# The first RMSNorm of a hybrid decoder step computed on channel-major x, with scale weights in eight pieces and the first GLU units taken chunk by chunk

## The chip, the cores and the metric

The kernel runs on the 8 cores of one Trainium2 chip. Every core works on its own sequence and no core waits for another. The metric is the device time of one execution on the slowest core, in microseconds. A core has TensorE (matmul), VectorE, ScalarE, GpSimd and SyncE; VectorE is DVE in the profile, ScalarE ACT, GpSimd POOL, SyncE SP. Each runs its own list of instructions in order, and they wait for one another only through semaphores. SyncE, ScalarE and GpSimd issue the transfers.

## The reference

One layer of a decoder: a mixer sub-layer (gMLP branch and conformer convolution branch, merged by gates), a SwiGLU FFN, a final RMSNorm. A core has 2176 tokens (one prompt of 2048 and 16 running sequences of 8) of width 1024. What matters here is the beginning:

```
mod = silu(c) @ w_ada + b_ada
sh1, sc1, gt1, sh2, sc2, gt2 = split(mod, 6)
h = rmsnorm(x, g_norm1) * (1.0 + sc1) + sh1
...
proj = h @ w_in + b_in
z, glu_in, gates = split(proj, [2 * W_A, 2 * W_A + 2 * W_B])
ga, gb = split(glu_in, 2)
glu = ga * sigmoid(gb)
cv, new_buf = causal_depthwise_conv(glu, conv_buf, conv_w, conv_b)
```

## The kernel before

**Layout.** Almost everything is channel-major: 128 channels in the partitions, tokens along the free dimension, 8 chunks (`KC`) of 128 channels. `hT` is the modulated, normed x in bfloat16, chunks by tokens. Tokens are cut into five blocks, `BLK`: 512, 512, 384, 384, 384; the last block ends with the 128 sample tokens, whose shift and scale are their own for each sequence.

**The first norm.** x comes token-major (`xc`), 17 tiles of 128 tokens, 512 KB each, into a ring of eight (`XIN`). ScalarE squares a tile with a running sum, GpSimd makes the reciprocal root by two small operations, VectorE rescales the tile (`XN`), and TensorE turns it with 8 transposes through PSUM (`turn_half`, `turn_sample`). VectorE takes the even chunks out of PSUM and ScalarE the odd ones, each with scale and shift (`modulate`), into `hT`. The tables `N1_AT` and `N1_TURN` say after which GLU unit each tile is rescaled and each block turned. Shift and scale of block 0 come from `ada_panel`: 8 MB of float32 weights (`wada`, cast to bfloat16 on the way) in four transfers on GpSimd's queue, shift first, all eight chunks of it, then scale.

**The GLU loop.** 40 units, one for each pair of chunk j (of 8) and block st (of 5). A unit is 8 products for gb and 8 for ga, each into a bank of its own; two pairs of banks, used in turn, so unit n waits for the sigmoid and the GLU step of unit n - 2. ScalarE takes the sigmoid (`SIG`), VectorE multiplies (`glu`) into the staging tile `STG`. Weights come as panels of 512 KB (bfloat16) through a ring of eight (`load(n)`, GpSimd's queue); panels 2p and 2p + 1 serve chunks 2p and 2p + 1. Units 0 to 19 go over chunks 0 to 3 block by block, the others over chunks 4 to 7.

**The convolution.** When a chunk has all its blocks, ScalarE stores the staging tile to memory (`stage`, `xg`), and SyncE fetches it in another order (`fetch`, `X16`, lines of 288 bytes). A conv round is 48 products on one group of 64 channels with tap matrices that `spread` makes on VectorE and ScalarE; rounds 2j and 2j + 1 need chunk j. Eight rounds stand in the GLU loop at the units in `CONV_G`, eight between the tiles of the v rows, which follow the GLU loop and begin with L483. From there on come the u units, two branches, the output projection and the FFN.

**Waits** are written out as `wait_ge(semaphore, count)`. In the program's order on an engine nothing passes a waiting instruction.

## Time and profile before

| | us |
|---|---|
| median of 3 runs | 1184.54 |
| all runs | 1184.28, 1184.54, 1211.55 |
| profiled execution, its own time | 1183.88 |
| its span on the slowest core | 1182.8 |
| spans of the eight cores | 1179.2 to 1182.8 |
| TensorE busy | 1127.2 |
| VectorE, ScalarE, GpSimd busy | 558.4, 389.2, 216.4 |

The span runs from the first to the last instruction of a core. Busy time is the time in which an engine had a compute instruction running; a matmul that waits in the pipeline counts as busy too. Durations in the rows below are of this one execution.

### The profile page before, as it was taken

To read this page: it belongs to the slowest core of one execution; us is meant where nothing else is said; L and a number is where in the kernel's file an instruction comes from. 1 tells how busy PE (TensorE), PEld (TensorE's weight loads), DVE (VectorE), ACT (ScalarE), POOL (GpSimd) and SP (SyncE) were. 2 spreads that over 40 slices of the span, in tenths; PEclk is the share of its full clock that TensorE was granted. 3 is DMA by queue.
4 is the path that set the end of the run, shared out by engine and by line. 5 is a ranking of instruction groups with operands and counts; after the bars stand their busy time and mean duration, and the time that the engine had idled before them with its cause. 6 is when DMAs were issued, how large, how long until landed. Compare 5 with 4: busy or idle time off the path is not lost.

```text
span 1182.8 us, 20053 instructions; the slowest of 8 cores (1179.2 to 1182.8 us)
## 1 busy us (share of the span) xinstructions
PE 1127.2 (95%) x7182; PEld 634.1 (54%) x7182; DVE 558.4 (47%) x1057; ACT 389.2 (33%) x640; POOL 216.4 (18%) x305
## 2 busy tenths in 40 slices
PE   0689999999999999999999999999999999999996
PEld 0456557555555555555554545555555555555455
DVE  1346556587883555344445865222233222222498
ACT  2344246443333555822124763111000111111333
POOL 2113100222664000011106610100000000000443
PEclk9889999999999999999999999999999999999998
DMA  9974792600522211255565041711223221111034
GB/s 183 225 199 71 154 215 55 159 21 21 102 52 36 37 36 37 52 158 99 100 131 157 1 73 31 120 26 25 35 49 52 51 36 26 25 25 25 1 143 161
DMA packets 44441, 94.79 MB, mean 80 GB/s; under 512 B 21524, under 2 KB 24852, under 8 KB 43032
## 3 DMA queue, kind: packets, MB, share of 16 engines
q0 software_dynamic: 14112, 51.39, 26.1%
q1 hardware_dynamic: 26488, 36.09, 10.0%
...
q14 instruction: 37, 0.30, 0.1%
...
## 4 chain that ended last, share of the span: by engine, by line
PE 87%; DMA 7%; DVE 3%; issue 2%; ACT 1%; POOL 0%; SPq 0%; DVEq 0%; ACTq 0%; POOLq 0%
PE ps L363 79%; PE ps L488 5%; DMA W<-wp 3%; PE ps L360 2%; DMA x<-xg 2%; DMA xg<-stg 1%; DMA xin<-xc 1%; PE ps L483 1%; DVE x1b L922 1%; DVE xm L919 0%; DVE stg L922 0%; ACT h L719 0%; POOL adaw L1360 0%; DVE ps L1227 0%; DVE bt L922 0%
## 5 line engine op out<-in xcount | busy, mean ns | idle before, releaser
L363 PE MATMUL ps<-hT,W 128*128 128x384 bf16 (+1 forms) x1600 | 322.1, 351 | 4.8 <-DVE hT L925 2.1
L363 PE MATMUL ps<-h,W 128*128 128x384 bf16 (+1 forms) x1760 | 325.0, 347 | 0.8 <-DVE act L919 0.8
L363 PEld LDWEIGHTS ps<-h,W 128*128 128x128 bf16 x1760 | 171.7, 98 | 152.1 <-issue 1.8
L363 PEld LDWEIGHTS ps<-hT,W 128*128 128x128 bf16 x1600 | 154.3, 99 | 134.2 <-issue 13.2
L919 DVE TENSOR_TENSOR act<-ps,sg 128x384 bf16<-128x384 f32 (+1 forms) x110 | 67.1, 611 | 234.1 <-PE ps L363 230.7
L1319 POOL DMA_DIRECT2D W<-wp x90 | 48.6, 546 | 696.1 <-PE ps L363 673.2
L719 ACT ACTIVATE sg<-ps 128x384 f32<-128x384 f32 (+1 forms) x110 | 58.5, 532 | 323.9 <-PE ps L363 323.6
L363 PE MATMUL ps<-act,W 128*128 128x384 bf16 (+3 forms) x968 | 163.1, 331 | 0.0
L363 PEld LDWEIGHTS ps<-act,W 128*128 128x128 bf16 x968 | 91.1, 98 | 72.8 <-issue 2.0
L922 DVE SCALAR_TENSOR_TENSOR x1b<-ps,modT,x1b 128x512 f32<-128x512 f32 (+3 forms) x128 | 77.4, 607 | 92.5 <-PE ps L363 92.2
L719 ACT ACTIVATE sgt<-ps,vecT 128x384 bf16<-128x384 f32 (+1 forms) x80 | 49.3, 622 | 151.1 <-PE ps L363 119.3
L363 PE MATMUL ps<-nB,W 128*128 128x384 bf16 (+1 forms) x320 | 65.4, 347 | 0.0
L363 PE MATMUL ps<-S,W 128*128 128x384 bf16 (+1 forms) x320 | 65.4, 347 | 0.0
L922 DVE SCALAR_TENSOR_TENSOR stg<-ps,vecT,sig 128x512 bf16<-128x512 f32 (+3 forms) x48 | 40.8, 864 | 51.6 <-PE ps L363 41.0
L488 PE MATMUL ps<-W,hT 128*128 128x512 bf16 x272 | 64.3, 379 | 0.0
L922 DVE SCALAR_TENSOR_TENSOR SA<-ps,vecT,sgt 128x384 bf16<-128x384 f32 (+1 forms) x40 | 26.8, 670 | 72.1 <-PE ps L363 40.2
L363 PE MATMUL ps<-SA,W 128*128 128x384 bf16 (+1 forms) x320 | 59.6, 347 | 0.0
L922 DVE SCALAR_TENSOR_TENSOR ps<-ps,vecT,sgt 128x384 f32<-128x384 f32 (+1 forms) x40 | 27.1, 679 | 65.9 <-PE ps L363 59.1
L360 PE MATMUL ps<-ident,xn 128*128 128x128 f32 x136 | 21.6, 319 | 35.3 <-DVE xn L966 33.2
L719 ACT ACTIVATE tw<-taps,mask 128x384 bf16<-128x384 bf16 x80 | 42.2, 602 | 25.8 <-PE ps L363 25.8
L363 PEld LDWEIGHTS ps<-SA,W 128*128 128x128 bf16 x320 | 31.3, 98 | 28.7 <-issue 1.6
L363 PEld LDWEIGHTS ps<-nB,W 128*128 128x128 bf16 x320 | 31.3, 98 | 27.5
...
## 6 DMA issues: line engine op xcount, KB each, us to landing
...
xg<-stg ACTq DMA_DIRECT2D x8, 576.0 KB, 10.9
x<-xg SPq DMA_DIRECT2D x8, 576.0 KB, 10.1
x1b<-xt SPq DMA_DIRECT2D x3, 1536.0 KB, 18.3
adaw<-wada POOLq DMA_DIRECT2D x4, 1024.0 KB, 24.9
...
```

The source lines that it names most:

```text
L360: return e.transpose(out, in_, ident32)
L363: return e.matmul(out, lhsT=lhsT, rhs=rhs, start=k == 0, stop=k == last)
L483: e.matmul(o_, lhsT=SEL, rhs=BR[:, h * 512:(h + 1) * 512], start=True, stop=False)
L488: ins = e.matmul(o_, lhsT=hT[:, k, tt * 128:(tt + 1) * 128], rhs=wide(n)[:, k % 4, :], start=False, stop=k == KC - 1)
L719: return e.activation(out=out, in_=in_, func=func, **kw)
L919: return e.tensor_tensor(out=out, in0=in0, in1=in1, op=op)
L922: return e.scalar_tensor_tensor(out=out, in0=in0, scalar=scalar, in1=in1, op0=op0, op1=op1)
L1319: e.dma_start(out=dst, in_=wp[n][:, 0:w]).then_inc(d_w[n % NRING], 16)
```

## The change

x is read channel-major only (`xt`), block by block, into `XS`: blocks 0 and 1 in four pieces of two chunks, the others in two pieces of four. ScalarE squares each chunk; the sum over channels is a product with a matrix of ones, which leaves it in all partitions of a bank: for blocks 0 and 1 one product for each of the eight squares (`norm1_squares`), for the others GpSimd adds the squares first and one product follows (`add_norm1`, `norm1_sum`). ScalarE takes the root in the bank, VectorE the reciprocal (`recip1`), then VectorE multiplies each chunk by it in place (`scale1`), and ScalarE (block 1: VectorE) applies scale and shift into `hT`. There are no transposes.

The shift and scale weights come in eight transfers of 512 KB (as bfloat16), each with shift and scale of one chunk, and `shift_scale` makes both for a chunk when its piece is in. Units 0 and 1 (block 0) and the gb half of units 2 and 3 (block 1) run chunk by chunk as chunks of `hT` become ready. The units are reordered: 0 to 15 go over all eight chunks for blocks 0 and 1, 16 to 27 over chunks 0 to 3 for blocks 2 to 4, 28 to 39 over chunks 4 to 7. The conv rounds stand at units 32 to 39, the stagings at the units in `STAGE_AT`; history (`XH`), bias rows and panels 4 to 7 move as well. The `+` lines below are those of the new program; removed helpers are those of the section above.

```diff
-N1_AT = {2: (4, 5, 6, 7), 3: (8,), 4: (9,), 5: (10,), 6: (11,), 7: (12,), 8: (13,), 9: (14,), 10: (15,), 11: (16,)}
-N1_TURN = {2: (1, 0), 3: (1, 1), 5: (2, 0), 6: (2, 1), 9: (3, 0), 10: (3, 1), 13: (4, 0), 14: (4, 1)}
+N1_SQUARE = {2: (8, 9), 3: (11, 12), 4: (15, 16)}
+N1_SUM = {2: 11, 3: 14, 4: 18}
+N1_ROOT = {2: 12, 3: 15, 4: 19}
+N1_SCALE = {13: (2, 0, 4), 14: (2, 4, 8), 16: (3, 0, 3), 17: (3, 3, 6), 18: (3, 6, 8), 20: (4, 0, 3), 21: (4, 3, 6), 22: (4, 6, 8)}
+N1_SAMPLE = 22
+N1_BANK = (7, 6, 4, 5, 6)
+N1_COUNT = (8, 16, 17, 18, 19)
...
-CONV_G = {28: 0, 30: 1, 32: 2, 33: 3, 34: 4, 35: 5, 36: 6, 37: 7}
+CONV_G = {32 + i: i for i in range(8)}
+STAGE_AT = {26: 0, 27: 1, 28: 2, 29: 3, 34: 4, 35: 5}
...
-    if n < 4 * NST:
-        return n % 4, n // 4
-    pair, st, j = unit(n)
-    return j, st
+    if n < 16:
+        pair, r = divmod(n, 4)
+        return 2 * pair + r % 2, r // 2
+    if n < 28:
+        st, j = divmod(n - 16, 4)
+        return j, 2 + st
+    pair, r = divmod(n - 28, 6)
+    return 4 + 2 * pair + r % 2, 2 + r // 2
+def glu_banks(n):
+    return {2: (5, 4), 3: (7, 6)}.get(n, (2 * (n % 2) + 1, 2 * (n % 2)))
+def glu_before(n):
+    return n - 4 if n < 6 else n - 2
...
+    XS = [at(f"xs{b}", [128, KC, BLK[b][1]], F32, OFF_RD + (0, 16384, 32768, 0, 16384)[b]) for b in range(NST)]
+    SQ1 = [at(f"sqx{i}", [128, 512], F32, OFF_S + i * 2048) for i in range(4)]
+    AC1 = [at(f"acx{i}", [128, 512], F32, OFF_S + 8192 + i * 2048) for i in range(2)]
...
+        def shift_scale(c):
+            e.wait_ge(d_ada[c], 16)
+            if c >= 1:
+                e.wait_ge(v_mod, c)
...
+            ins.then_inc(pe_ad, 1)
+        def norm1_squares(b):
+            for c in range(KC):
+                e.wait_ge(a_sq1, KC * b + c + 1)
+                mm(bank(N1_BANK[b]), ones32, SQ1[c % 4], c, KC - 1).then_inc(pe_ss1, 1)
+        def norm1_sum(b):
+            w = BLK[b][1]
+            e.wait_ge(p_ac1, 7 * (b - 1))
+            e.wait_ge(a_sig, 4)
+            e.wait_ge(v_glu, 4)
+            mm(bank(N1_BANK[b])[:, 0:w], ones32, AC1[b % 2][:, 0:w], 0, 0).then_inc(pe_ss1, 1)
+        def first_products(c):
+            e.wait_ge(a_h, c + 1)
+            for n in range(2):
+                for panel, bk, landed in ((N_GLU, glu_banks(n)[0], pe_gb), (N_GLU + 1, glu_banks(n)[1], pe_ga)):
+                    if c == 0 and n == 0:
+                        e.wait_ge(d_w[panel], 16)
+                    ins = mm(bank(bk), cols(panel)[:, c, n * 128:(n + 1) * 128], hT[:, c, 0:512], c, KC - 1)
+                    if c == KC - 1:
+                        ins.then_inc(landed, 1)
+        def second_products(c):
+            e.wait_ge(v_h, c + 1)
+            for n in (2, 3):
+                ins = mm(bank(glu_banks(n)[0]), cols(N_GLU)[:, c, (n - 2) * 128:(n - 1) * 128], hT[:, c, 512:1024], c, KC - 1)
+                if c == KC - 1:
+                    ins.then_inc(pe_gb, 1)
+        e.wait_ge(v_one, 1)
+        norm1_squares(0)
+        shift_scale(0)
+        norm1_squares(1)
+        shift_scale(1)
+        shift_scale(2)
+        for c in range(3, KC):
+            if c == KC - 1:
+                second_products(5)
+            shift_scale(c)
+            for k in {3: (0, 1, 2), 4: (3,), 5: (4,), 6: (5,), 7: (6,)}[c]:
+                first_products(k)
+            for k in {5: (0, 1, 2), 6: (3, 4), 7: (6,)}.get(c, ()):
+                second_products(k)
+        first_products(7)
+        second_products(7)
+        for n in (2, 3):
+            if n == 2:
+                e.wait_ge(v_mod, KC)
+                e.wait_ge(v_xr, 16)
+            for k in range(KC):
+                ins = mm(bank(glu_banks(n)[1]), cols(N_GLU + 1)[:, k, (n - 2) * 128:(n - 1) * 128], hT[:, k, 512:1024], k, KC - 1)
+            ins.then_inc(pe_ga, 1)
...
-            if 0 < n < 4 * NST and n % 4 == 0:
+            if j == 0:
                 e.wait_ge(v_h, H_AT[st][0])
                 e.wait_ge(a_h, H_AT[st][1])
-            for panel, bk, landed in ((N_GLU + 2 * pair, 2 * (n % 2) + 1, pe_gb), (N_GLU + 2 * pair + 1, 2 * (n % 2), pe_ga)):
+            bb, ba = glu_banks(n)
+            for panel, bk, landed in ((N_GLU + 2 * pair, bb, pe_gb), (N_GLU + 2 * pair + 1, ba, pe_ga)):
                 if st == 0:
                     e.wait_ge(d_w[panel % NRING], d_w_at(panel))
-                if n >= 2 and bk % 2 == 1:
-                    e.wait_ge(a_sig, n - 1)
-                elif n >= 2:
-                    e.wait_ge(v_glu, n - 1)
+                e.wait_ge(a_sig if bk % 2 == 1 else v_glu, glu_before(n) + 1)
                 for k in range(KC):
-                    if n == 0 and bk == 1:
-                        e.wait_ge((v_h, a_h)[k % 2], k // 2 + 1)
                     ins = mm(bank(bk)[:, 0:w], cols(panel)[:, k, (j % 2) * 128:(j % 2 + 1) * 128], hT[:, k, t0:t0 + w], k, KC - 1)
                 ins.then_inc(landed, 1)
-            if n == 12:
-                turn_sample()
-            if n in N1_TURN:
-                turn_half(*N1_TURN[n])
+            for b in range(2, NST):
+                if n == N1_SUM[b]:
+                    norm1_sum(b)
...
+        def square(b, c):
+            n = KC // len(d_xs[b])
+            i = KC * b + c
+            w = BLK[b][1]
+            if c % n == 0:
+                e.wait_ge(d_xs[b][c // n], 16)
+            if 4 <= i < 20:
+                e.wait_ge(pe_ss1, i - 3)
+            elif i >= 20:
+                bb, cc = divmod(i - 4, KC)
+                e.wait_ge(p_ac1, 7 * (bb - 2) + max(cc, 1))
+            act(SQ1[i % 4][:, 0:w], XS[b][:, c, :], AF.Square).then_inc(a_sq1, 1)
+        def root1(b):
+            e.wait_ge(pe_ss1, N1_COUNT[b])
+            rr = bank(N1_BANK[b])[:, 0:BLK[b][1]]
+            act(rr, rr, AF.Sqrt, bias=epsT[:, 0:1], scale=1.0 / D).then_inc(a_rt1, 1)
+        def modulate(b, c):
+            l0, w = BLK[b][0], BLK[b][1] if b < NST - 1 else 256
+            e.wait_ge(v_xr, KC * b + c + 1)
+            if b == 0:
+                e.wait_ge(v_mod, c + 1)
+            act(hT[:, c, l0:l0 + w], XS[b][:, c, 0:w], AF.Identity, bias=modc(M_SH1, c), scale=modc(M_G1, c)).then_inc(a_h, 1)
+        e.wait_ge(v_const, 2)
+        for b in range(2):
+            for c in range(KC):
+                square(b, c)
+            root1(b)
+        for c in range(KC):
+            modulate(0, c)
...
-            for tt in N1_AT.get(n, ()):
-                square(tt)
+            for b in range(2, NST):
+                if n == N1_ROOT[b]:
+                    root1(b)
             e.wait_ge(pe_gb, n + 1)
...
-            act(SIG[n % 2][:, 0:w], bank(2 * (n % 2) + 1)[:, 0:w], AF.Sigmoid, bias=vcol(j, R_BIN + 3)).then_inc(a_sig, 1)
-            if n in N1_TURN:
-                modulate_half(*N1_TURN[n])
+            act(SIG[n % 2][:, 0:w], bank(glu_banks(n)[0])[:, 0:w], AF.Sigmoid, bias=vcol(j, R_BIN + 3)).then_inc(a_sig, 1)
+            for b in range(2, NST):
+                if n in N1_SQUARE[b]:
+                    for c in range(4):
+                        square(b, 4 * N1_SQUARE[b].index(n) + c)
+            if n in N1_SCALE:
+                b, c0, c1 = N1_SCALE[n]
+                for c in range(c0, c1):
+                    modulate(b, c)
+            if n in STAGE_AT:
+                stage(STAGE_AT[n])
...
+        def shift_scale(c):
+            e.wait_ge(pe_ad, c + 1)
+            pm = bank(4)[:, 34 * c:34 * c + 34]
+            e.tensor_scalar(out=modT[:, c, :], in0=pm[:, 0:17], scalar1=vcol(c, R_BADA), scalar2=None, op0=ALU.add)
+            ts(modT[:, 8 + c, :], pm[:, 17:34], scb[:, c:c + 1], vcol(c, R_G1), ALU.add, ALU.mult).then_inc(v_mod, 1)
+        def recip1(b):
+            w = BLK[b][1]
+            rr = bank(N1_BANK[b])[:, 0:w]
+            e.wait_ge(a_rt1, b + 1)
+            e.reciprocal(out=rr, in_=rr).then_inc(v_r1, 1)
+        def scale1(b, c):
+            if c == 0:
+                e.wait_ge(v_r1, b + 1)
+            x = XS[b][:, c, :]
+            tt_(x, bank(N1_BANK[b])[:, 0:BLK[b][1]], x, ALU.mult).then_inc(v_xr, 1)
+        def modulate(b, c):
+            l0, w = BLK[b]
+            e.wait_ge(v_xr, KC * b + c + 1)
+            e.wait_ge(v_mod, c + 1)
+            ts(hT[:, c, l0:l0 + w], XS[b][:, c, :], modc(M_G1, c), modc(M_SH1, c), ALU.mult, ALU.add).then_inc(v_h, 1)
...
+        recip1(0)
+        for c in range(4):
+            scale1(0, c)
+        shift_scale(0)
+        for c in range(4, KC):
+            scale1(0, c)
+        shift_scale(1)
+        shift_scale(2)
+        recip1(1)
+        shift_scale(3)
+        for c in range(4):
+            scale1(1, c)
+        shift_scale(4)
+        for c in range(4, KC):
+            scale1(1, c)
+        shift_scale(5)
+        for c in range(6):
+            modulate(1, c)
+        for c in (6, 7):
+            shift_scale(c)
+            modulate(1, c)
         for n in range(NG):
-            for tt in N1_AT.get(n, ()):
-                xn(tt)
             glu(n)
-            if n == 15:
+            if n == 24:
                 bias_rows()
-            if n == 12:
-                e.wait_ge(pe_tr1, 9)
-                modulate_tile(hT[:, :, 2048:2176], PS3[2], M_G1, M_SH1, 16).then_inc(v_h, 1)
-            if n in N1_TURN:
-                modulate_half(*N1_TURN[n])
-            if n in (26, 27):
-                spread(n - 26)
+            for b in range(2, NST):
+                if n == N1_ROOT[b]:
+                    recip1(b)
+            if n in N1_SCALE:
+                b, c0, c1 = N1_SCALE[n]
+                for c in range(c0, c1):
+                    scale1(b, c)
+            if n == N1_SAMPLE:
+                e.wait_ge(v_xr, 40)
+                modulate_tile(hT[:, :, 2048:2176], XS[4][:, :, 256:384], M_G1, M_SH1, 16).then_inc(v_h, 1)
+            if n in (29, 30):
+                spread(n - 29)
...
+        def add_norm1(b):
+            w = BLK[b][1]
+            ac = AC1[b % 2][:, 0:w]
+            for c in range(1, KC):
+                e.wait_ge(a_sq1, KC * b + c + 1)
+                if c == 1:
+                    if b == 4:
+                        e.wait_ge(pe_ss1, N1_COUNT[2])
+                    first = SQ1[KC * b % 4][:, 0:w]
+                else:
+                    e.wait_ge(p_ac1, 7 * (b - 2) + c - 1)
+                    first = ac
+                e.tensor_tensor(out=ac, in0=first, in1=SQ1[(KC * b + c) % 4][:, 0:w], op=ALU.add).then_inc(p_ac1, 1)
+        load(0)
+        load(1)
+        for c in range(KC):
+            e.dma_start(out=ADAW[:, c, :], in_=wada[:, c, :]).then_inc(d_ada[c], 16)
+        load(2)
+        load(3)
...
+        for n in range(4, 8):
+            load(n)
+        add_norm1(2)
+        add_norm1(3)
+        e.wait_ge(a_h, 16)
+        e.dma_start(out=XH, in_=hist).then_inc(d_hist, 16)
+        add_norm1(4)
...
+        def piece(b, i):
+            n = KC // len(d_xs[b])
+            l0, w = x_col(b) + n * i * BLK[b][1], BLK[b][1]
+            e.dma_start(out=XS[b][:, n * i:n * i + n, :].rearrange("p k t -> p (k t)"), in_=xt[:, l0:l0 + n * w]).then_inc(d_xs[b][i], 16)
+        piece(0, 0)
+        piece(0, 2)
+        for i in range(4):
+            piece(1, i)
+        e.wait_ge(d_w[3], 16)
+        for b in range(2, NST):
+            if b == 3:
+                e.wait_ge(a_h, 8)
+            elif b == 4:
+                e.wait_ge(v_h, 8)
+            for i in range(2):
+                piece(b, i)
...
+        for j in range(0, KC, 2):
             gf_store(j)
+            gf_store(j + 1)
+            if j < 6:
+                fetch(j)
+                fetch(j + 1)
...
+    wada = np.stack([np.concatenate([col(w_ada, c * 128, 128), col(w_ada, D + c * 128, 128)], axis=2).reshape(128, 2048) for c in range(KC)], axis=1)
```

## Rows read from the trace of the kernel before

**Rows 1.** The page, part 1: busy us (share) xinstructions.

```profile
PE 1127.2 (95%) x7182; PEld 634.1 (54%) x7182; DVE 558.4 (47%) x1057; ACT 389.2 (33%) x640; POOL 216.4 (18%) x305
```

**Rows 2.** The chain of waits, 0 to 330 us: start us, us, what.

```profile
82.47 3.45 PE ps L363 x16
...
97.20 2.60 PE ps L363 x16
...
125.36 11.29 DMA xg<-stg
...
157.72 50.12 PE ps L363 x560
```

**Rows 3.** Timeline of TensorE: start us, us, what, count [idle before <-releaser].

```profile
41.38 12.65 PE L363 MATMUL ps<-hT,W 128*128 128x512 bf16 x48
...
72.41 8.75 PE L363 MATMUL ps<-hT,W 128*128 128x512 bf16 x32 [2.10 <-DVE hT L925]
...
183.09 2.77 PE L363 MATMUL ps<-hT,W 128*128 128x384 bf16 x16
...
187.94 2.77 PE L363 MATMUL ps<-hT,W 128*128 128x384 bf16 x16
```

**Rows 4.** Timeline of ScalarE, 17 to 26 us.

```profile
17.45 1.06 ACT L719 ACTIVATE sqj<-xin 128x1024 bf16<-128x1024 f32 x1 [7.96 <-DMA xin<-xc]
...
25.53 1.06 ACT L719 ACTIVATE sqj<-xin 128x1024 bf16<-128x1024 f32 x1 [6.94 <-DMA xin<-xc]
```

**Rows 5.** Timeline of GpSimd at 3 us: its DMA issues.

```profile
3.09 1.64 POOL L1360 DMA_DIRECT2D adaw<-wada  x3 [0.15 <-issue]
```

**Rows 6.** DMA issues at 3.1 us: KB each, us to landing.

```profile
adaw<-wada POOLq DMA_DIRECT2D x1, 1024.0 KB, 22.1
```

**Rows 7.** Groups of ScalarE by form: busy us, mean ns | idle before.

```profile
L719 ACT ACT_TABLE_LOAD x29 | 37.2, 1283 | 16.6 <-DMA vecT<-vecs 7.9 <-PE ps L488 4.6 <-PE ps L363 3.7
...
L719 ACT ACTIVATE sig<-ps,vecT 128x384 bf16<-128x384 f32 x24 | 13.8, 574 | 23.5 <-PE ps L363 18.5 <-DVE gf L922 2.7 <-DVE stg L922 2.3
...
L719 ACT ACTIVATE sig<-ps,vecT 128x512 bf16<-128x512 f32 x16 | 10.9, 682 | 21.4 <-PE ps L363 21.4
...
L719 ACT ACTIVATE sq<-x1b 128x512 f32<-128x512 f32 x16 | 10.1, 630 | 19.7 <-DVE x1b L922 19.7
...
L719 ACT ACTIVATE ps<-ps,epsT 128x384 f32<-128x384 f32 x5 | 2.7, 538 | 0.0
```

**Rows 8.** Groups of VectorE's instructions by form.

```profile
L922 DVE SCALAR_TENSOR_TENSOR stg<-ps,vecT,sig 128x512 bf16<-128x512 f32 x16 | 18.2, 1138 | 28.5 <-PE ps L363 28.5
...
L922 DVE SCALAR_TENSOR_TENSOR stg<-ps,vecT,sig 128x384 bf16<-128x384 f32 x16 | 14.5, 905 | 15.9 <-PE ps L363 9.8 <-ACT sig L719 6.1
...
L919 DVE TENSOR_TENSOR xm<-ps,x1b 128x384 f32<-128x384 f32 x24 | 12.3, 547 | 0.0
...
L925 DVE TENSOR_SCALAR nB<-vr,mv,rstd 128x1024 bf16<-128x1024 f32 x15 | 11.9, 796 | 1.4 <-DMA gf<-gf 1.4
...
L919 DVE TENSOR_TENSOR xm<-ps,x1b 128x512 f32<-128x512 f32 x16 | 10.9, 678 | 0.0
...
L1227 DVE RECIPROCAL ps<-ps 128x192 f32<-128x192 f32 x6 | 7.7, 1329 | 0.0
...
L1227 DVE RECIPROCAL ps<-ps 128x256 f32<-128x256 f32 x4 | 7.0, 1752 | 0.0
...
L922 DVE SCALAR_TENSOR_TENSOR BR<-brt,negm,brf 2x1024 bf16<-2x1024 bf16 x2 | 2.5, 1272 | 0.2
```

**Rows 9.** One stretch: busy us (count) by engine, clock, DMA share, GB/s.

```profile
72.00:76.00 4.00, 3.59 (x10) 1.37 (x11) 0.80 (x2) 1.34 (x3) 0.74 (x2) 0.63 1.43 299
```

**Rows 10.** Timeline of SyncE at 51 us.

```profile
51.15 0.30 SPq L1467 DMA_DIRECT2D brf<-rows  x1
```

**Rows 11.** Groups of GpSimd's instructions by form.

```profile
L1445 POOL TENSOR_TENSOR ac<-ac,sq 128x384 f32<-128x384 f32 x18 | 18.0, 1000 | 6.8 <-ACT sq L719 5.9
```

**Rows 12.** Timeline of ScalarE in the FFN at 691 us.

```profile
691.74 1.89 ACT L719 ACTIVATE h<-xm,modT 128x384 bf16<-128x384 f32 x3
```

231 lines of the change are left out of this document (61 added, 170 removed).

## The prediction

> **What bounds the kernel now.** I read the busy shares first: TensorE 95% of the span, VectorE 47%, ScalarE 33% [rows 1]. So the program is as long as TensorE's work plus the few stretches in which TensorE waits, and the chain of waits [rows 2] shows where: almost all before 208 us, where transfers stand in it. A unit of the GLU loop is 3.45 us for 512 columns and 2.60 us for 384 [rows 2], and one unit with one conv round is 187.94 - 183.09 = 4.85 us [rows 3]. So 16 x 3.45 + 24 x 2.60 + 8 x 2.25 = 117.6 + 18.0 = 135.6 us of work lies between the first GLU product at 41.38 [rows 3] and the v rows, which start at 157.72 + 50.12 = 207.84 [rows 2]. That stretch is 166.5 us long; 31 us of it are transposes, waits and slow clock, and 41.4 us lie before it. From the v rows on both programs do the same work, so I forecast one number: when the v rows start. The profiled execution took 1183.88 us for a span of 1182.8; the median of the runs is 1184.54, which is the same within 0.7.
>
> **The start: when are units 0 to 3 done?** Removed: all 136 transposes, the token-major x and its rescaling. Added: 40 squares, two times eight ones-products, roots, reciprocals, 40 scalings. The new order makes block 1 of x part of the start: ScalarE squares block 1 and takes its root before it modulates a single chunk of block 0, TensorE's ones-products of block 1 stand ahead of scale piece 1, and VectorE's scalings of block 1 stand ahead of its steps on scale pieces 4 to 7. So the date is set by the landing of block 1. SyncE's queue brings two pieces of block 0 and all four of block 1, beside GpSimd's queue. In the trace ScalarE's squares of SyncE's two x tiles started at 17.45 and 25.53, each as its tile landed [rows 4], and the second scale transfer landed at 3.09 + 22.1 = 25.2 [rows 5, 6]. In those 8 us one x tile (0.5 MB) and one scale transfer (2 MB as float32) passed: 2.5 MB in 8 us, and 4 to 1 for GpSimd. GpSimd's lines were 16 KB per partition against 4 KB; now they are 8 KB against 4 KB. I take 2 to 1: a piece of x then costs 1.5 MB x 3.2 = 4.8 us. Counted from 11.4 us, when ScalarE's two pieces are in, with a first part already moved: 15.0, 19.8, 24.6, 29.4, 34.2, 39.0. At 4 to 1 it is 8 us for each: 17.4 + 5 x 8 = 57. At 1 to 1 it is 3.2 each: 31. From 39.0 on the path is serial: two squares (0.63 each [rows 7]), a product and a root 2 us, the steps on pieces 1 and 2 another 1 us, reciprocal of 512 columns 3.4 (two halves of 1.75 [rows 8]), eight scalings of 0.68 = 5.4, five small steps with their TensorE halves 3, eight modulations at half of the 0.80 that 1024 elements take [rows 8] = 3.4 with the waits for pieces 6 and 7, then the last products: 6 of chunk 7 and 16 that are left, 22 x 0.216 = 4.8. Sum 39 + 24.3 = 63.3, and 1.7 for a slow clock: after a wait of 2.1 us 32 products took 8.75 us instead of 6.9 [rows 3], at a granted clock of 0.63, a mean over 1.2 and 2.4 GHz [rows 9]. **Units 0 to 3 end at 65.** Scale piece 7 (about 50 us by bytes: before, panel 3 had landed and with it 14 MB were in when SyncE went on at 51.15 [rows 10]; up to piece 7 it is 14 MB again) is not what comes last, and panels 2 and 3 (2 MB more, 57) are hidden too. If they and piece 7 came last, units 0 to 3 would end at 58, so the bounds are 58 and 65 + 18 = 83.
>
> The Trainium skill (DMA: Bandwidth & Descriptors, "Queues, rings and completion order") says that each DMA engine takes turns between queues packet by packet. If the packets on both sides were equal this would be the 1 to 1 case, 7 us earlier; the rows show 4 to 1 at their sizes, so I keep it as a rival.
>
> **Units 4 to 11** need nothing late: 8 x 3.45 = 27.6. **Unit 11 ends at 92.6.** Costed at nothing here: panels 4 to 7 and block 2 (3.5 MB after 58 us, in by 70; needed at 79), the squares of block 2 on ScalarE (0.69 + 4 x 0.63 = 3.2 at most of 3.45 per unit [rows 7]), GpSimd's seven adds of 1.0 [rows 11] within two units. Had block 2 no cover, ScalarE would hold sigmoid 9 behind it. Behind ScalarE's waits for these squares stand the sigmoids, and behind those TensorE's banks; behind GpSimd's adds stand the history and the tap panels, which are not due before unit 32. The renumbered waits, the ones and the identity in places of their own and the earlier zeroing of the staging tiles are done long before anyone asks for them.
>
> **Blocks 2 to 4: a serial chain takes the place of the turns.** In the new loops ScalarE does sigmoid n, then the modulations of that unit's chunks, then sigmoid n + 1; each modulation waits for a scaling on VectorE, which stands behind GLU n on VectorE, which waits for sigmoid n. TensorE can be two units ahead at most (two pairs of banks). So a unit with three chunks costs 0.57 + 0.90 + 0.55 + 2.1 = 4.1 us [rows 7, 8] where TensorE needs 2.60 (the 2.1 are three modulations: 1.89 in a row [rows 12], and 0.2 for the steps from engine to engine); and with four chunks of a 512 unit 0.69 + 1.14 + 0.55 + 2.8 = 5.2 against 3.45. Before each block there is a root with its table and the sigmoid's table again, 1.28 + 0.54 + 1.28 [rows 7], and a reciprocal of 2 x 1.33 = 2.6 [rows 8] between two GLU steps. Block by block, from the end of the one to the end of the next:
> - block 2, from the end of unit 11: sum and squares 1.1, root 1.8, sigmoid 12 with table 2.0, GLU 1.1, reciprocal 2.6, GLU 13 1.1, then 3.4, 0.7, 1.1, 3.4 = 18.3. TensorE needs 15.3 for units 12 to 15 and two sums. Late by 3.
> - block 3: root 1.8, sigmoid 15 2.0, GLU 1.1, reciprocal 2.6, then for units 16 to 18 0.9 + 2.7, 0.6 + 0.9 + 2.7, 0.6 + 0.9 + 2.0 = 18.8. TensorE needs 11.1. Late by 7.7.
> - block 4: the same with narrower chunks, and the sample tile's two operations over 1024 elements (2.7, from four of 0.68 [rows 8]) = 20. TensorE needs 10.4. Late by 9.6.
>
> **Unit 24 starts at 92.6 + 57 = 149.6,** 20 us later than TensorE's own work. What speaks for it in the trace: in the FFN the modulations of the second norm stand one unit after their scalings, and three of them go through in 1.89 us at 691.74 with no wait ahead of them [rows 12]; here they stand in the unit of their scalings.
>
> The Trainium skill (ScalarE: Activation LUTs, "What ACT_TABLE_LOAD costs") gives 1.28 us for the load and 1.38 us more for a drain at every switch. The trace agrees with the 1.28 but shows no drain that is paid beside it. By the page six switches would cost 8 us more, and the time would be 1200.
>
> **Unit 24 to the v rows.** 16 x 2.60 = 41.6 and 18.0 for eight conv rounds. The bias rows, moved behind unit 24, keep VectorE for 4.5 us (two of 1.27 [rows 8] and two casts of nearly that); with two units of lead 1.3 us of it are left over. The slow clock after the last wait: 1.8, as above. Then the data of conv round 0. Before, staging at 125.36 led to round 0 at 157.72, 32 us [rows 2], 11.3 of them for the staging itself, with a long backlog (taps, history, panel 11, four stagings, four fetches), and 31 us of units covered it. Now the staging stands at unit 26, some 7 us after unit 24 starts, and round 0 comes after unit 32, 18 us after it. The history goes earlier, and one fetch starts after one staging, so I take 10 + 10 us: 21 with the issue, 3 us of wait. Bounds: 0, and the 32 us of before, which leaves 14.
>
> The panels for the v rows (12 and 13 after unit 33, 16 after the fifth tap spread) have 19 us until they are needed, four units and four conv rounds; nothing for them, and what of that time runs out is TensorE waiting at the first v row.
>
> **Sum:** 149.6 + 41.6 + 18.0 + 1.3 + 1.8 + 3 = 215.3 against 207.8: 7.5 us later. 1183.9 + 7.5 = **1191 us**, 0.6% above before. The start gives back: without the chain of blocks 2 to 4 the change would win 13 us.
>
> **Rivals.**
> - *The chain hides* (TensorE stays ahead because the steps overlap more than I count): 20 us less, 1171; with an even share of x as well 1164. For it: neither engine is heavily loaded [rows 1]. Against: all the links are waits on each other, not load.
> - *Even shares for x*: block 1 at 31, units 0 to 3 at 58, 1184.
> - *Slower: GpSimd's queue keeps 4 to 1.* Block 1 lands at 57, everything after it is 18 us later: 1209. It decides as soon as block 1 lands after about 56 us; it is the last SyncE piece that shows it. For it: that ratio is in the trace [rows 4 to 6]. Against: the lines on GpSimd's queue are halved.
> - *The fetch for conv round 0 takes its 32 us again*: 11 us more, 1202.
>
> **Chances.** The forecast 0.45; the chain hides 0.20; even shares 0.12; 4 to 1 0.12; slow fetch 0.11. Faster or slower by over 2% (under 1161, over 1208; about what a measurement can tell from no change) is then 0.06 and 0.13, and 0.81 lies between. The range reaches from below the case of the hidden chain, 1167, to the case of 4 to 1, 1209.
>
> **What the profile after will show.** The last square of block 1 at about 40 us; unit 4's products at 65; the first products of units 16, 20 and 24 each after a wait, at about 111, 130 and 150, released by ScalarE's hT; sigmoids of units 14, 17, 18, 21 and 22 right behind modulations; conv round 0 released by a transfer within 3 us; v rows at 215. I am wrong if units 16 to 23 run at 2.6 us each, or if unit 4 starts far from 65.

## The result, and the profile after

The changed kernel takes 1197.78 us (median of four, 1196.29 to 1200.01) against 1184.41 beside it: ratio 1.0117 with a 95% interval of 1.0105 to 1.0129, 13.4 us slower. I had forecast 1191. The profiled execution took 1200.01, 16.1 more than that of before; it is the slowest of the four, and the times of the changed kernel below are those of its slowest core, core 5, if no other is named. In some executions of many versions the cores of one die were held at a lower granted clock and the time was longer (1205 us or more for the kernel before); times here are those without it, and only the ratios of e13 and e17 have a few of the others in them.

The page of after, part 1; what answers to it is [rows 1].

```profile
span 1198.9 us, 19961 instructions; the slowest of 8 cores (1191.1 to 1198.9 us)
PE 1133.8 (95%) x7084; PEld 625.2 (52%) x7084; DVE 573.2 (48%) x1086; ACT 410.2 (34%) x670; POOL 226.0 (19%) x296
```

TensorE's busy share is that of before. Of the 16.1 us, 9.5 are idle time of TensorE (1198.9 - 1133.8 = 65.1 us against 1182.8 - 1127.2 = 55.6) and 6.6 are busy time, though the trace has 98 products fewer; part of that is work at the lower clock, shown below. The chain of waits of after (start us, us, what), to be held against [rows 2]:

```profile
6.63 32.10 DMA xs<-xt
39.64 3.67 PE ps L374 x20
63.44 30.82 PE ps L374 x142
101.78 1.81 DVE ps L1031
135.98 2.56 DVE ps L1031
150.44 9.50 PE ps L374 x40
160.21 11.95 DMA xg<-stg
172.34 13.02 DMA x<-xg
185.70 38.29 PE ps L374 x496
```

It has three waits, one for each of the change's parts: x block 1 until 38.7, the norms of blocks 2 to 4 (two of whose reciprocals, L1031, stand in it) up to 150.4, and two transfers in a row, staging and fetch, up to conv round 0 at 185.70. The v rows start at 185.70 + 38.29 = 224.0, against 207.8 [rows 2]: 16.1 us, the whole difference of the two executions. TensorE's timeline of after on the same core (start, us; in brackets the idle time before and what ended it), the starts with the waits that I had forecast:

```profile
63.44 32.53 PE L374 MATMUL ps<-hT,W 128*128 128x512 bf16 x150 [0.30 <-ACT hT L756]
113.48 2.76 PE L374 MATMUL ps<-hT,W 128*128 128x384 bf16 x16 [2.40 <-ACT hT L756]
126.33 1.62 PE L374 MATMUL ps<-acx,ones 128*128 128x384 f32 x2 [3.18 <-POOL acx L1457]
142.01 2.76 PE L374 MATMUL ps<-hT,W 128*128 128x384 bf16 x16 [1.15 <-ACT sig L756]
150.44 12.09 PE L374 MATMUL ps<-hT,W 128*128 128x384 bf16 x56 [5.67 <-DVE hT L977]
185.70 2.72 PE L374 MATMUL ps<-tw,x 128*128 128x128 bf16 x24 [8.35 <-DMA x<-xg]
```

The last line is the one that matters: 8.35 us for the data of conv round 0, where I had 3. On the other seven cores it is 6.5 to 8.0. And the engine starts slowly after it. The windows of the same core (us; busy time and count of TensorE, its weight loads, VectorE, ScalarE and GpSimd; granted clock, DMA share, GB/s):

```profile
176.00:180.00 4.00, 1.34 (x9) 0.59 (x6) 1.47 (x4) 0.58 (x1) 0.00 (x0) 1.00 1.01 264
180.00:184.00 4.00, 0.00 (x0) 0.00 (x0) 0.00 (x0) 0.00 (x0) 0.00 (x0) 0.51 1.13 303
184.00:188.00 4.00, 2.30 (x23) 2.33 (x24) 0.69 (x1) 0.00 (x0) 0.00 (x0) 0.50 0.94 204
188.00:192.00 4.00, 4.00 (x41) 2.71 (x40) 2.06 (x5) 2.11 (x5) 0.00 (x0) 0.71 1.00 179
```

The clock falls from its upper to its lower level (2.4 to 1.2 GHz) while TensorE waits and stays there until about 190. Between 185.7 and 192 that costs 2.3 x 0.50 + 4 x 0.29 = 2.3 us.

The other seven cores are ahead of core 5 before this wait: they start unit 24 at 144.4 to 148.2 and the v rows at 216.5 to 221.5. From unit 24 to the v rows it is 71.7 to 74.3 us on all eight (73.5 on core 5), where I had 215.3 - 149.6 = 65.7.

### The profile page after: what moved, and what is told of

The parts are those of the page before. It is cut to its first block, busy times and chain, and to the rows that moved or that the text cites. A ratio compares the mean times of both kernels' runs of the same rounds, so it can differ in the third digit from the quotient of the medians.

```text
span 1198.9 us, 19961 instructions; the slowest of 8 cores (1191.1 to 1198.9 us)
## 1 busy us (share of the span) xinstructions
PE 1133.8 (95%) x7084; PEld 625.2 (52%) x7084; DVE 573.2 (48%) x1086; ACT 410.2 (34%) x670; POOL 226.0 (19%) x296
## 4 chain that ended last, share of the span: by engine, by line
PE 85%; DMA 5%; DVE 4%; ACT 3%; issue 3%; SPq 0%; POOL 0%; ACTq 0%; DVEq 0%; POOLq 0%
PE ps L374 79%; PE ps L525 5%; DMA xs<-xt 3%; PE ps L371 1%; DMA x<-xg 1%; DMA xg<-stg 1%; DVE xs L977 1%; ACT hT L756 1%; PE ps L520 1%; DVE x1b L980 1%; ACT L756 1%; DVE xm L977 0%; DVE ps L1031 0%; ACT sig L756 0%; SPq L1567 0%
## 5 line engine op out<-in xcount | busy, mean ns | idle before, releaser
L374 PE MATMUL ps<-hT,W 128*128 128x384 bf16 (+1 forms) x1600 | 325.7, 353 | 14.4 <-DVE hT L977 5.7
L756 ACT ACT_TABLE_LOAD x36 | 46.2, 1283 | 16.1 <-DMA vecT<-vecs 9.2
L374 PE MATMUL ps<-tw,x 128*128 128x128 bf16 (+1 forms) x512 | 38.6, 217 | 8.4 <-DMA x<-xg 8.4
## 6 DMA issues: line engine op xcount, KB each, us to landing
xs<-xt SPq DMA_DIRECT2D x6, 768.0 KB, 13.4
```

The costliest lines, as they stand in the source:

```text
L374: return e.matmul(out, lhsT=lhsT, rhs=rhs, start=k == 0, stop=k == last)
L756: return e.activation(out=out, in_=in_, func=func, **kw)
```

## The experiments

Ratios are to the kernel before on the same chip, with 95% intervals; a ratio step of 0.001 is 1.2 us.

### The start: how two queues share

**e5: scale weights in four transfers of 16 KB lines.**

```diff
-for c in range(KC):
-    e.dma_start(out=ADAW[:, c, :], in_=wada[:, c, :])
+for c in range(0, KC, 2):
+    e.dma_start(out=ADAW[:, c:c + 2, :], in_=wada[:, c:c + 2, :])
```

> The changed kernel with one edit: the scale weights come in four transfers of two chunks each, so each line of a row that GpSimd's queue moves is 16 KB and not 8 KB; x's lines stay at 4 KB. Nothing else is touched. Theory (the two queues share by the length of their lines, which my prediction took for its 2 to 1): the share goes to 4 to 1, x block 1 lands up to 18 us later (near 57 instead of 39), the first chunk-7 products start up to 18 us later, and as block 1 bounds units 4 to 7 and the units after them are run back to back, most of it reaches the v rows: 1203 to 1213 us. Rival (the share does not depend on the length of a line here): the last squares of block 1 stay within 2 us of 38.9, and the time is the changed kernel's 1198 +- 2; the last pair of chunks may then cost the scale products 1 us for coming in larger pieces.

Measured: 1212.64 us, 1.0225 (1.0208 to 1.0241), 12.8 us above the changed kernel. ScalarE's squares of block 1, first after, then e5:

```profile
34.19 1.15 ACT L756 ACTIVATE sqx<-xs 128x512 f32<-128x512 f32 x2 [3.36 <-DMA xs<-xt]
38.87 1.15 ACT L756 ACTIVATE sqx<-xs 128x512 f32<-128x512 f32 x2 [3.53 <-DMA xs<-xt]
```

```profile
35.77 1.15 ACT L756 ACTIVATE sqx<-xs 128x512 f32<-128x512 f32 x2 [6.95 <-DMA xs<-xt]
43.20 1.15 ACT L756 ACTIVATE sqx<-xs 128x512 f32<-128x512 f32 x2 [6.28 <-DMA xs<-xt]
51.54 1.15 ACT L756 ACTIVATE sqx<-xs 128x512 f32<-128x512 f32 x2 [7.19 <-DMA xs<-xt]
```

A piece of x comes every 4.7 us after the change and every 7.4 to 8.3 us here; I had worked out 4.8 and 8. The 12.7 us by which the last squares are later arrive in full at the end. So in these two versions the share goes as the length of the lines, the date 39 was no luck, and the even share is out. The edit also makes four transfers of eight, and no run separates the number of transfers from the length of the lines. The Trainium skill (DMA: Bandwidth & Descriptors, "Queues, rings and completion order") has each engine change queues after a packet. The rows agree if a packet holds the same number of lines on either side, which no run here shows.

**e4: two of block 1's four pieces on ScalarE's queue.** `piece(1, 1)` and `piece(1, 3)` behind ScalarE's pieces of block 0; SyncE keeps 0 and 2.

> The changed kernel with two of the four pieces of x block 1 issued by ScalarE instead of SyncE: same bytes, two queues. Share theory (each queue gets its turns, x is held back by the scale weights ahead of it on GpSimd's queue): block 1 lands 6 to 10 us earlier than 38.8, the scale weights as much later, at about 50; units 0 to 3 end 4 to 8 us earlier, whole 1190 to 1194. Rival, the bytes alone decide: block 1 lands at the same time and nothing moves; or scale piece 7 becomes the last and eats the gain, 1196 or more.

Measured: 1193.93 us, 1.0085 (1.0067 to 1.0103), 3.9 us under the changed kernel. The last squares of block 1 that wait for their data:

```profile
32.50 1.26 ACT L756 ACTIVATE sqx<-xs 128x512 f32<-128x512 f32 x2 [1.43 <-DMA xs<-xt]
```

They start at 32.50 and not at 38.87, 6.4 us sooner, which is within the 6 to 10 us that I expected: a third queue takes a share of its own. Not all of it arrives: the root of block 1 starts at 38.28 and not at 42.98, and the last stretch of block 0's products on the eight cores at 55.9 in the mean and not at 60.0. That is 4.1 us, as the time has it (57.27 against 63.44 on the slowest cores, where the start of the changed kernel also suffers from the low clock, see below).

### The norms of blocks 2 to 4

**e2: the serial chain pulled apart.** Scalings of four chunks to a unit, each block's first scalings one unit earlier, each modulation one unit after its scaling; the modulations start at the units where they started before, those of blocks 3 and 4 end a unit sooner.

```diff
-N1_SCALE = {13: (2, 0, 4), 14: (2, 4, 8), 16: (3, 0, 3), 17: (3, 3, 6), 18: (3, 6, 8), 20: (4, 0, 3), 21: (4, 3, 6), 22: (4, 6, 8)}
-N1_SAMPLE = 22
+N1_SCALE = {12: (2, 0, 4), 13: (2, 4, 8), 15: (3, 0, 4), 16: (3, 4, 8), 19: (4, 0, 4), 20: (4, 4, 8)}
+N1_MOD = {13: (2, 0, 4), 14: (2, 4, 8), 16: (3, 0, 4), 17: (3, 4, 8), 20: (4, 0, 4), 21: (4, 4, 8)}
+N1_SAMPLE = 21
...
-            if n in N1_SCALE:
-                b, c0, c1 = N1_SCALE[n]
+            if n in N1_MOD:
+                b, c0, c1 = N1_MOD[n]
                 for c in range(c0, c1):
                     modulate(b, c)
```

> The changed kernel with only the place of the steps changed: scalings of a block in two groups of four at the two units that follow its root, modulations one unit later than their scalings. Roots, tables and reciprocals stay. Serial loop theory (sigmoid, GLU, scaling, modulation, next sigmoid): the loop is cut, unit 24 starts 12 to 16 us earlier, whole about 1183 to 1186. Rival, the roots with tables and reciprocals are what is late: unit 24 starts under 5 us earlier, whole above 1192. The wait of conv round 0 should stay at 8 us, since its distance to the staging stays.

Measured: 1185.05 us, 1.0012 (1.0002 to 1.0023), 12.7 us under the changed kernel by the medians. TensorE's timeline of e2's slowest core:

```profile
59.70 32.53 PE L375 MATMUL ps<-hT,W 128*128 128x512 bf16 x150 [0.29 <-ACT hT L757]
131.57 4.13 PE L375 MATMUL ps<-hT,W 128*128 128x384 bf16 x24 [1.36 <-DVE stg L981]
136.92 9.26 PE L375 MATMUL ps<-hT,W 128*128 128x384 bf16 x56 [1.22 <-DVE hT L978]
169.84 2.72 PE L375 MATMUL ps<-tw,x 128*128 128x128 bf16 x24 [8.55 <-DMA x<-xg]
```

Unit 24 starts at 136.9 instead of 150.4, but 3.7 us of that are the start of the program, where this core is quicker (59.70 against 63.44) and which the edit does not touch. Counted from there, unit 24 comes 150.44 - 63.44 = 87.0 us later in the changed kernel, on all eight cores, and 77.2 to 78.3 us later in e2: 9.8 us of the 20 that I gave the chain are won back by order alone. The rest of the gain stands behind unit 24. The wait ahead of it is 1.22 us and not 5.67, and the 56 products after it take 9.26 us and not 12.09, 2.8 us less; 9.8 + 2.8 is nearly the 12.7 of the medians. The wait for conv round 0 is untouched, since staging moves along with the unit. So the chain was real.

**e1: three roots and six table loads less.** For blocks 2 to 4 ScalarE copies the sum in place of taking its root, so these norms have another scale; all else runs as it did.

```diff
-act(rr, rr, AF.Sqrt, bias=epsT[:, 0:1], scale=1.0 / D)
+act(rr, rr, (AF.Sqrt if b < 2 else AF.Identity), bias=epsT[:, 0:1], scale=1.0 / D)
```

> The changed kernel with the square root of blocks 2 to 4 left out: ScalarE does Identity in its place, which needs no table of its own, so the two table loads per block go and everything else stays. Serial chain theory: both loads (2 x 1.28 us) stand on the path of each block, so unit 24 starts about 7.7 us earlier than 150.4 and the whole is about 1190. Rival, the chain has slack beside the loads (GpSimd's adds or TensorE come last): less than 3 us. By the figure of the Trainium skill (ScalarE: Activation LUTs, What ACT_TABLE_LOAD costs), 2.66 us per switch, it would be 16 us.

Measured: 1191.83 us, 1.0066 (1.0048 to 1.0084), 6.0 us less. Six loads of 1.28 are 7.7 us; from the last stretch of block 0's products to unit 24 it is 80.9 to 81.1 us on the eight cores and not 87.0, so 6.1 of the 7.7 were on the path. In the changed kernel the loads follow each other closely (ScalarE's timeline of after):

```profile
96.76 1.28 ACT L756 ACT_TABLE_LOAD   x1
98.06 0.56 ACT L756 ACTIVATE ps<-ps,epsT 128x384 f32<-128x384 f32 x1
98.63 1.28 ACT L756 ACT_TABLE_LOAD   x1
99.92 0.69 ACT L756 ACTIVATE sig<-ps,vecT 128x512 bf16<-128x512 f32 x1
```

The root starts 1.30 us after its load, the sigmoid 1.29 after its own. The Trainium skill (ScalarE: Activation LUTs, "What ACT_TABLE_LOAD costs") adds 1.38 us of drain at every switch, with which, as an estimate, this edit would have won 16 us. Neither the rows nor the time agree: the 7.7 us of the measured 1.28 alone are already more than was won.

### The data of conv round 0

What does the 8 us wait consist of? The fetch takes 13.0 us. Beside it run the weight panels that GpSimd's queue sends for, and the later stagings.

**e6: panels 11 and later held** until the first staged block has been fetched, by one line ahead of GpSimd's loop over those panels:

```diff
+e.wait_ge(d_x16[0], 16)
 for n in (11, 12, 13, 16, 14, 15):
```

> The changed kernel with one wait more: GpSimd's queue does not send for weight panel 11 and those behind it until the fetch of the first staged x block has landed. Theory (the fetch is slowed by panels that are under way beside it): the 13.0 us of the fetch fall towards 10, the wait of conv round 0 falls from about 8 to 4 or 5 us on every core, less of the rounds runs at the low clock behind it, and the time is 1193 to 1195. Rival (the fetch takes what it takes whatever else is moved, or the panels that matter were sent for before it): the wait stays at 6.5 to 8.4 and the time at 1198 +- 2. What would make it slower: a conv round or a unit that then waits for its late panel.

Measured: 1194.97 us, 1.0071 (1.0050 to 1.0093), 5.4 us less by the ratios. Over the eight cores the wait falls from 6.5 to 8.4 us to 2.1 to 6.8, the fetch from 12.5 to 15.3 us to 9.5 to 11.4. Its slowest core, in the chain of waits:

```profile
147.29 8.86 PE ps L374 x40
156.42 12.29 DMA xg<-stg
168.88 11.41 DMA x<-xg
```

**e3: rounds later, panels free.** The rounds stand after units 35, 36, 37 (two), 38 (two), 39 (two) and not one after each from 32 on.

```diff
-CONV_G = {32 + i: i for i in range(8)}
+CONV_G = {35: (0,), 36: (1,), 37: (2, 3), 38: (4, 5), 39: (6, 7)}
```

> The changed kernel with the conv rounds of the GLU loop at units 35, 36, 37, 37, 38, 38, 39, 39 in place of 32 to 39, so that 7.8 us more of units stand ahead of round 0. Distance theory (the staging at unit 26 is too near to round 0 for 25 us of transfers): the wait of 8.1 us and the slow clock behind it, 2.3 us, go: about 1187 to 1189. Rival, the rounds in pairs are paced by VectorE and ScalarE (3.9 us each against 2.25) and the panels for the v rows come late: what is won is lost again, 1196 or more.

Measured: 1200.4 us, 1.0141 (1.0123 to 1.0160): a miss, where I had expected 1187 to 1189. The cores fall apart. Core 2 (span 1184.2) waits for no transfer; core 3 (1201.5) has this in its chain:

```profile
149.66 9.54 PE ps L374 x40
159.46 11.64 DMA xg<-stg
171.28 22.26 DMA x<-xg
193.97 9.87 PE ps L374 x112
```

The fetch takes 22.3 us and not 13. Units 33 and 34 now run ahead of round 0 and free the slots of panels 12 and 13, whose transfers (and the stagings 4 and 5) then run beside the fetch: on core 3 GpSimd sends for the two panels at 178.4 and 179.7, in the changed kernel at 192.0 and 193.3, when the fetch has landed. Distance alone lengthens the transfer that it was to hide. The number is the rival's (1196 or more), the cause is not.

**e7: e3 with the hold of e6.**

> The kernel with the conv rounds moved later (three units between the last staging and round 0 more, the last six rounds in pairs), and with the hold of weight panels 11 and on until the first staged block has landed. The one without the hold took 1200.4, and its cores split: three had a fetch of about 14.6 us and ended at 1184 to 1187, five had a fetch of some 22 us beside panels and later stagings, waited 9 to 10 us and ended at 1194 to 1201. Theory (distance and contention together make the wait of round 0): with the panels held every core is like the three quick ones, no core waits over 3 us for round 0, and the time is 1187 to 1190. Rival (the later stagings or the other cores' traffic slow the fetch, not this core's panels): some cores still wait 8 us or more and the time is 1196 to 1201.

Measured: 1194.04 us, 1.0072 (1.0056 to 1.0088). No core waits for round 0 any more, as expected, and the time is still that of e6, neither the 1187 to 1190 of the theory nor the 1196 of the rival. What takes its place are waits of up to 3.4 us for the buffers of the sample's conv rows, whose transfer takes 10.5 to 13.8 us where it stands in the chain of waits, and on core 0 one of 4.6 us for the third fetch, which takes 22.5. **e9: the hold, and each round one unit later** (`{33: (0,), 34: (1,), ... 38: (5,), 39: (6, 7)}`):

> The changed kernel with the panels 11 and on held until the first staged block has landed, and each conv round one unit later (rounds 6 and 7 together after the last unit). With the hold alone round 0 waited 2.1 to 6.8 us and the time fell by 5.5 us; with the hold and the rounds three units later and in pairs no core waited for round 0, but the paired rounds waited some 4.6 us for the buffers of the sample's conv rows, whose transfer took 13 us. Theory (the wait of round 0 with the slow clock behind it is worth the 8.7 us that the forecast missed, and a unit of 3 us more of distance is enough once the panels are held): round 0 waits 0 to 3.5 us, none of the rounds 1 to 5 waits, and the time is 2 to 4 us under that of the hold alone, so 1.004 of the kernel before. Rival (the row buffers wait whenever the rounds move): no gain on the hold alone, ratio 1.007.

Measured: 1196.35 us, 1.0094 (1.0077 to 1.0112): no gain on the hold alone (1.0071), as the rival had it, and rather a loss. The chain of e9's slowest core shows why:

```profile
161.25 10.02 DMA xg<-stg
171.45 9.64 DMA x<-xg
181.43 2.31 PE ps L374 x48
185.83 15.37 DMA csd<-cvs
```

Staging and fetch here take the 10 + 10 us that I had assumed. But the 16 KB of the sample's conv rows (csd<-cvs) take 15.4 us beside the panels that are let go at once, 5.3 to 6.9 in the changed kernel; there are two buffers for them, so a round waits for the transfer of two rounds before.

**e13: e9 with four row buffers**, two more in space that lies idle in these rounds.

```diff
+def cvs_of(ic):
+    return ic % 4 if ic < 8 else ic % 2
...
-    CVS = [at(f"cvs{i}", [16, 8, 64], BF16, OFF_S + 12288 + i * 1024) for i in range(2)]
+    CVS = [at(f"cvs{i}", [16, 8, 64], BF16, (OFF_S + 12288, OFF_S + 13312, OFF_RB + 14848, OFF_RB + 8704)[i]) for i in range(4)]
...
-            if ic >= 2:
-                e.wait_ge(d_csd[ic % 2], 16 * (ic // 2))
+            if ic >= 4:
+                e.wait_ge(d_csd[cvs_of(ic)], 16 * sum(cvs_of(k) == cvs_of(ic) for k in range(ic)))
```

> The changed kernel with the panels held, the conv rounds one unit later (this pair took 1.0094 of the kernel before) and four buffers instead of two for the sample's conv rows of the first eight rounds, so that a round waits for the transfer of four rounds before it. Theory (the row buffers took back what the missing wait of round 0 gave): the waits of 1 to 3.7 us in front of round 4 are gone, round 0 waits 0 to 3 us, ratio 1.004 to 1.006. Rival (DVE's and ScalarE's own work between late rounds is the limit, not the buffers): 1.009 again, with the same waits released by something else.

Measured: 1192.0 and 1192.8 us in two executions beside 1183.8 and 1184.5 of the kernel before, that is 1.007, between the theory and its rival. The ratio over all, 1.0125, has an interval of 0.9992 to 1.0258, so the gain is not shown. The waits for the row buffer are gone; on two cores (0 and 5) the third fetch is late instead, by 0.6 and 3.9 us.

**e17: four row buffers, the hold, and the rounds of e3.** Nothing of the start or of the norms is touched.

> The changed kernel, with the norms' schedule and the fill untouched, the panels held, the rounds three units later with the last six in pairs, and four row buffers. Theory (the 8.7 us that the forecast missed at the v rows are the wait of round 0 and the low clock behind it): no wait for round 0, at most 1.5 us for the rounds behind it, v rows near 215 to 217 and not 216.5 to 223.9, a time of 1189 to 1191, ratio 1.004 to 1.006. Rival (the rest of it came from somewhere else, the start of unit 24 or the rounds themselves): 1193 or more, ratio 1.0075 or more.

Measured: five executions took 1189.3 to 1192.2 us, median 1191.0, beside six of before with a median of 1184.8: 1.005, and 7 us under the changed kernel (the ratio over all is 1.0083, 0.9998 to 1.0169). The profiled execution took 1190.7, 9.3 less than that of after. TensorE's timeline on its slowest core:

```profile
149.42 12.10 PE L377 MATMUL ps<-hT,W 128*128 128x384 bf16 x56 [5.66 <-DVE hT L980]
183.96 1.50 PE L377 MATMUL ps<-tw,x 128*128 128x128 bf16 x24
202.11 1.50 PE L377 MATMUL ps<-tw,x 128*128 128x128 bf16 x24 [1.03 <-DMA x<-xg]
```

Round 0 starts without a wait, and the bias product of the first v row stands at 214.58, 65.2 us after unit 24; in the changed kernel it was 223.92 - 150.44 = 73.5. That is 8.3 us, with unit 24 in its old place: the wait and the clock behind it. No core waits for round 0, and from unit 24 to the v rows it is 63.8 to 66.0 us over the eight cores, against 71.7 to 74.3 in the changed kernel and 65.7 in my forecast.

### All together

**e10: e2 and e4** (no edit at the rounds).

> The schedule that spreads the norms' chain over more units (alone: ratio 1.0012) and the third and fourth piece of x block 1 on ScalarE's queue (alone: 4 us under the changed kernel), and nothing on the conv rounds. Theory (the fill and the chain are separate terms): units from 4 on start 4 to 5 us sooner, the ratio is 0.997 to 0.999, that is 1180 to 1182. Rival (what comes sooner is waited out at conv round 0, since the stagings of other cores and the panels come at their own times): 1.001, with a wait of 10 us or more at round 0.

Measured: 1183.25 us, 0.9981 (0.9971 to 0.9992); e2 alone 1.0012. The terms add, with 6.4 to 9.0 us of wait left at round 0.

**e8: e2, e4, e6 and the rounds of e3.**

> All that gained, together: the schedule of the variant that took 1185.05 (the norms' chain spread over more units), the third and fourth piece of x block 1 on ScalarE's queue, the conv rounds later, and the panels held until the first staged block has landed. Theory (three separate terms: the serial chain, the fill, and the wait of round 0): 1185 less 4 for the fill, less 8 for the wait and the slow clock behind it, so 1171 to 1175, 10 us or more under the kernel before. Rival 1 (the terms are in one chain: what is won at the fill is lost in the wait of the fetch, since units come sooner and the fetch does not): 1181 to 1185. Rival 2 (the paired rounds cost by themselves, for the weights that they need come late): 1185 or more.

Measured: 1177.67 us, 0.9932 (0.9917 to 0.9948), between the forecast and its first rival: round 0 waits on no core, rounds 4 and 5 wait up to 2.4 us, here too for row buffers. With the rounds closer, **e11** (as in e9) and **e12** (`{34: (0,), 35: (1,), 36: (2,), 37: (3,), 38: (4, 5), 39: (6, 7)}`):

> The spread schedule, the fill on two queues, the hold, and the conv rounds each one unit later with one pair at the end. With the pairs and three units later the ratio was 0.9932, with no wait for round 0 on any core but 3 us in front of the paired rounds. Theory (the fetch lands some 6 us after the old place of round 0, so one unit of 3 us leaves a wait of about 3 us; the rounds behind it wait for nothing): the same 0.993 +- 0.001. Rival: the low clock after that wait costs more than the pairs did, 0.996.

> As the one before with the rounds two units later: rounds 0 to 3 one for each unit, then two pairs. Theory: no wait for round 0 beyond 1 us, and the pair that waited longest (rounds 2 and 3, 2 us, for the row buffer) is gone, so 0.991 to 0.993, the fastest of all. Rival (the transfers of the conv rows are slow as long as the held panels come in, whatever the rounds' spacing): a wait of 2 us or more in front of round 2 or 4, and 0.993 or more.

Measured: 1181.21 us, 0.9961 (0.9945 to 0.9977), and 1180.46 us, 0.9961 (0.9947 to 0.9976). Both rivals have the number. e12's has the mechanism too: its slowest core waits 3.98 us ahead of round 4, for the row transfer (16.1 us). e11's had named the low clock behind the wait of round 0; but that wait is 2.9 us at most, and the longest waits stand ahead of round 4, for row buffers and on core 0, 4.4 us, for the third fetch.

Then the same three placements with four row buffers: **e14** (e11), **e16** (e12), **e15** (e8).

> The spread schedule, block 1 on two queues, the panels held, the rounds one unit later, and four row buffers. With two buffers it was 0.9961. Theory: the waits of 0.6 to 4.4 us in front of the fourth and fifth rounds go, 0.992 to 0.994. Rival: no gain, 0.996, if the rounds wait for a fetch or a tap matrix instead.

> As before with the rounds two units later, the last four in pairs, and four row buffers. With two buffers it was 0.9961, with waits of 2 to 4 us in front of round 4. Theory: 0.991 to 0.993, since the long wait in front of round 4 was for the row buffer. Rival: 0.996.

> As before with the rounds three units later and the last six in pairs, and four row buffers. With two buffers it was 0.9932. Theory: the waits in front of rounds 4 and 6 (up to 2 and 2.3 us) shrink, but in pairs a round also waits for its tap matrices, so 0.990 to 0.993. Rival: the pairs wait for the tap matrices as long as they did for the rows, 0.993.

Measured: e14 1179.12 us, 0.9956 (0.9932 to 0.9980); e16 1177.56, 0.9928 (0.9888 to 0.9969); e15 1175.56, 0.9921 (0.9892 to 0.9949). The buffers give little in e14, where the third fetch takes over (up to 3.2 us), and their share in e15 and e16 is within the intervals. e15 has the lowest ratio, 9 us under the kernel before and 23 under the changed one; its interval overlaps those of e8 and e16. **e18: e15 without the hold.**

> The fastest version (spread schedule, block 1 on two queues, rounds three units later, four row buffers; 0.9921 with the hold) without the hold of the panels. Theory (contention: the panels that go out beside the fetch and the later stagings slow them, as they did where the rounds were later and nothing was held): waits of 5 us or more come back on some cores at round 0 or at the third fetch, and the ratio is 0.996 or more. Rival (with three units of distance and four row buffers the transfers have time enough): 0.992 again.

Measured: 1186.95 us, 1.0013 (0.9999 to 1.0027), 11 us above e15. Its core 1:

```profile
142.45 11.54 DMA xg<-stg
154.17 23.92 DMA x<-xg
178.51 14.49 PE ps L378 x176
```

The fetch takes 23.9 us, and four cores wait 10.5 to 11.4 us for round 0's fetch. Three pairs that differ by the hold alone show that the panels slow the fetch: the changed kernel and e6, e3 and e7, e18 and e15. The hold acts on all eight cores at once, so these pairs do not tell a core's own panels from those of its neighbours. And it moves the long transfer more than it removes it: where the panels were held and round 4 waited for the third fetch, as it did on some cores from e13 to e17, that fetch took 20 to 23 us. It is only less on the path there.

## Why the forecast was too low

**The step that failed is the term "3 us of wait" for conv round 0.** I took 18 us from staging to round 0 and 10 + 10 us for the transfers. Measured: staging at 160.21, 9.8 us after unit 24 starts and not 7; 12.0 + 13.0 us; 8.35 of wait, 5.4 more than forecast. And 2.3 us of low clock behind it, for which I had no term. Unit 24 itself started 0.8 late. 5.4 + 2.3 + 0.8 = 8.5 of the 8.6 us between the forecast of the v rows, 215.3, and 223.9. The step fails on every core: from unit 24 to the v rows all eight took 6.0 to 8.6 us more than forecast. e17 takes this wait away and gets 8.3 us back. Staging and fetch together took 23.4 to 25.0 us over the eight cores, where I had 20; with the panels held, in e6 and e9, they took 19.0 to 23.7 on the cores whose wait shows them. I had asked what the fetch waits for and not what runs beside it; the DMA share is over 1.0 in the windows from 176 to 184.

**Block 1 of x at 39.0**: its last squares start at 38.87, on the other cores at 36.9 to 39.1. Right, for the right reason (e5).

**Units 0 to 3 end at 65**: 63.44 + 22 x 0.217 = 68.2, 3.2 late. On the other cores the same sum gives 62.2 to 65.9, from 0.9 late to 2.8 early. Most of what sets core 5 apart is the slow clock, for which I had 1.7 us. Its windows:

```profile
40.00:44.00 4.00, 3.30 (x21) 1.34 (x20) 0.44 (x2) 1.04 (x3) 0.00 (x0) 0.57 1.05 168
56.00:60.00 4.00, 4.00 (x26) 1.69 (x25) 1.81 (x5) 0.82 (x1) 0.00 (x0) 0.50 0.10 20
```

At these clocks TensorE's last ones-products of block 1 take 3.24 us, where core 0 needs 1.96 and I had 2 for product and root. The stretch from the first modulated chunks of block 1 to the last of block 0, 54.69 to 63.44, takes 8.75 us, on six of the other cores 6.06. VectorE waits in it for scale piece 7, whose products stand behind ten GLU products (2.92 us here, 1.43 on core 7). VectorE's timeline of after:

```profile
57.94 0.23 DVE L1024 TENSOR_SCALAR modT<-ps,vecT 128x17 f32<-128x17 f32 x1 [1.11 <-PE ps L374]
61.95 0.24 DVE L1024 TENSOR_SCALAR modT<-ps,vecT 128x17 f32<-128x17 f32 x1 [2.92 <-PE ps L374]
```

**Units 4 to 11, 27.6 us**: ended at 95.8, as the later start has it.

**The serial chain, 57 us**: 150.44 - 95.82 = 54.6. Block 2 took 17.7 (I had 18.3), block 3 18.1 (18.8), block 4 18.9 (20). The mechanism holds, e2 takes 9.8 us of it away, and "the chain hides" is out. What I had costed at nothing shows once: TensorE waits 3.18 us for GpSimd's adds before the sum of block 4. Three of these adds also stand in the chain of waits, for ScalarE's last squares of block 4 wait for them, and the first modulation of block 3 stands behind these squares:

```profile
118.14 1.00 POOL acx L1457
119.28 1.00 POOL acx L1457
120.42 1.00 POOL acx L1457
```

VectorE's scaling for that modulation is ready within 0.1 us of the last square, so the adds cost next to nothing there. The chain's 2.4 us and the start's 3.2 nearly cancel, so unit 24's date, 149.6 against 150.4, looks better than its terms, and that is luck: on the other cores, with a start near 65 or before it, unit 24 came 1.4 to 5.2 us sooner than forecast.

**The other rivals**: 4 to 1 is what e5 makes of it (block 1 then comes at 51.5, not at 57), and the changed kernel has 2 to 1. The slow fetch (32 us again, 1202) lay on the right side and was named, but as a backlog in the queues; 25 us came, beside panels under way. **From the v rows on** both programs take the same time, 975 us: right.

**"Without the chain the change would win 13 us"**: not as it stood. e2 is at 1.0012: it takes out about half of the 20 us, and the wait of 6.6 to 8.6 us at round 0 is still in it. With the chain shortened and the start and the round's wait mended too (e15) it wins 9.
